# Reordering the start of a two-layer decoder trunk: gate sums, selector constants, weight loads and one norm-weight wait

### What does this kernel compute?

```python
def gated_deltanet_mixer(h, w_in, conv_w, a_log, dt_bias, norm_w, w_out):
    proj = h @ w_in
    qkv, z, b_logit, a_logit = jnp.split(proj, ...)
    qkv = jax.nn.silu(causal_depthwise_conv(qkv, conv_w))           # width 4
    q, k, v = jnp.split(qkv, [GDN_QK, 2 * GDN_QK], axis=-1)         # 8 key heads, 16 value heads, 128 each
    q, k = l2_normalize(q), l2_normalize(k)                         # repeated for 16 heads
    beta = jax.nn.sigmoid(b_logit)
    g = -jnp.exp(a_log) * jax.nn.softplus(a_logit + dt_bias)
    o = chunked_gated_delta_rule(q, k, v, g, beta)                  # chunks of 64, g cumulated in a chunk
    o = rms_norm(o, norm_w) * jax.nn.silu(z)
    return o.reshape(bsz, t, GDN_V) @ w_out

def short_conv_mixer(h, w_in, conv_w, w_out):
    u, b_gate, c_gate, z = jnp.split(h @ w_in, 4, axis=-1)
    y = b_gate * causal_depthwise_conv(c_gate * u, conv_w)          # width 3
    return (y * jax.nn.silu(z)) @ w_out

def reference(x, ...):                                              # x: (8, 2048, 1024) float32
    for i, mixer in enumerate([gated_deltanet_mixer, short_conv_mixer]):
        h = rms_norm(x, pre_norm_w[i])
        x = x + rms_norm(mixer(h, ...), post_norm_w[i])
    return x
```

### What was edited?

Five things move. PE waits for const_ready behind the two gate-sum matmuls instead of ahead of them. DVE signals `gates` before the level sums (E_l) and waits for the level rows by a semaphore of their own. On POOL, onehot and sel are built in the norm loop after the fifth tile (t == 4), and the level masks start one tile later. `loads` issues the second set of projection weights in step 1 instead of step 0, and the second gate weights in step 3 instead of step 0. In the output projection, DVE scales the first tile before it waits for the second layer's norm weight.

```diff
--- before.py
+++ after.py
@@ -423,11 +423,11 @@
                 if 10 <= t < 14:
                     css_one(0, t - 10)
             bg(NT - 1)
-            e.wait_ge(S("const_ready"), 1)
             e.wait_ge(S("graw_ready"), 1)
             gr2 = graw.rearrange("p a b -> p (a b)")
             mm(psum[:, LM, 0:256], Tri, gr2).then_inc(S("cum_done"), 1)
             mm(psum[:, LM, 256:512], onesF, gr2).then_inc(S("cum_done"), 1)
+            e.wait_ge(S("const_ready"), 1)
             for s in range(NW + 2):
                 w0, w1, w2 = s, s - 1, s - 2
                 if 0 <= w2 < NW:
@@ -774,7 +774,7 @@
             def ycopy(n, c):
                 e.wait_ge(S("yt_mm"), 2 * n + c + 1)
                 if n == 0 and c == 0:
-                    e.wait_ge(S("gates"), 1)
+                    e.wait_ge(S("E_l"), 1)
                     e.wait_ge(S("gnw2"), 1)
                 t0 = tok(n, c)
                 act(yT[:, 4 * grp(n):4 * grp(n) + 4, t0:t0 + 128],
@@ -1099,17 +1099,17 @@
             tt(f2(gl), f2(gl), fl(cg), ALU.subtract).then_inc(S("glsub"), 1)
             e.wait_ge(S("ga"), 5)
             tt(fl(clb), fl(cg), f2(lb), ALU.add)
-            stt(fl(nbeg), fl(beta), -1.0, f2(eg), ALU.mult, ALU.mult)
-            e.wait_ge(S("const_ready"), 1)
+            stt(fl(nbeg), fl(beta), -1.0, f2(eg), ALU.mult, ALU.mult).then_inc(S("gates"), 1)
+            e.wait_ge(S("gc"), 5)
+            e.wait_ge(S("level_rows"), 1)
             for lv in range(1, 7):
                 nk = 64 >> lv
                 if nk > 1:
                     i = e.tensor_reduce(out=E_l[:, lv:lv + 1], in_=eblk[lv], axis=mybir.AxisListType.X, op=ALU.add)
                 else:
                     i = e.tensor_copy(out=E_l[:, lv:lv + 1], in_=eblk[lv])
-            i.then_inc(S("gates"), 1)
-            e.wait_ge(S("gates"), 1)
-            e.wait_ge(S("gc"), 5)
+            i.then_inc(S("E_l"), 1)
+            e.wait_ge(S("E_l"), 1)
             for s in range(NW + 2):
                 w0, w1, w2 = s, s - 1, s - 2
                 if 0 <= w1 < NW:
@@ -1245,8 +1245,8 @@
                 stt(hn[t % 2], xs[t % 4][:], rsq[2][:, t:t + 1], wn[1][:], ALU.mult, ALU.mult).then_inc(S("hn_ready"), 1)
 
             e.wait_ge(S("wpost0"), 16)
+            out_scale(0, 0)
             e.wait_ge(S("wpre1"), 16)
-            out_scale(0, 0)
             for t in range(1, NT):
                 out_scale(0, t)
                 mid_norm(t - 1)
@@ -1467,12 +1467,13 @@
             sows = swout_d.rearrange("(j p) c -> p j c", p=128)
 
             def loads(s):
-                if s == 0 or s == 2:
+                if s == 1 or s == 2:
                     for i in range(8):
-                        weights(1 + s // 2, i)
-                if s == 0 or s == 5 or s == 10:
+                        weights(s, i)
+                g = {3: 1, 5: 2, 10: 3}.get(s)
+                if g:
                     for p in range(4):
-                        gate_weights(1 + s // 5, p)
+                        gate_weights(g, p)
 
             def refill(u):
                 if 88 <= u < 96:
@@ -1508,26 +1509,28 @@
                 if t == 3:
                     put(nm0[:], -1.0)
                     pick(nm0[:], nm0[:], [[-2, 64]], ALU.is_equal, 0.0, 0, 1)
-                if 4 <= t < 8:
-                    level_mask(t - 3)
+                if t == 4:
+                    for kh in range(2):
+                        put(onehot[kh][:], 0.0)
+                        for a in range(3):
+                            o2 = onehot[kh][:].rearrange("p (a b) -> p a b", a=2)
+                            pick(o2, o2, [[-1, 2], [0, 256]], NE, 1.0, -(32 * a + 2 * kh), 1)
+                    put(sel[:], 0.0)
+                    for a in range(3):
+                        pick(sel[:], sel[:], [[-1, 8], [0, 128]], NE, 1.0, -(32 * a + 4), 1)
+                if 5 <= t < 8:
+                    level_mask(t - 4)
                 if t >= 8:
                     carried(t - 8)
                 if 9 <= t < 13:
                     square(0, t - 9)
-            for lv in range(5, 7):
+            for lv in range(4, 7):
                 level_mask(lv)
             for lv in range(1, 7):
                 level_rows(lv)
-            put(emask[:], 0.0)
+            e.memset(emask[:], 0.0).then_inc(S("level_rows"), 1)
+            e.wait_ge(S("level_rows"), 1)
             pick(emask[:], emask[:], [[1, 128]], GE, -1.0e30, 0, -1)
-            for kh in range(2):
-                put(onehot[kh][:], 0.0)
-                for a in range(3):
-                    o2 = onehot[kh][:].rearrange("p (a b) -> p a b", a=2)
-                    pick(o2, o2, [[-1, 2], [0, 256]], NE, 1.0, -(32 * a + 2 * kh), 1)
-            put(sel[:], 0.0)
-            for a in range(3):
-                pick(sel[:], sel[:], [[-1, 8], [0, 128]], NE, 1.0, -(32 * a + 4), 1)
             e.wait_ge(S("gnw"), 16)
             e.tensor_scalar(out=gnw[:], in0=gnw[:], scalar1=128.0 ** 0.5, scalar2=0.0, op0=ALU.mult,
                             op1=ALU.add).then_inc(S("gnw2"), 1)
```

### What did one profiled run look like?

How to read it: one execution, slowest core, us unless ns; L and a number is a source line. 1 busy time by engine, 2 the same in 40 slices (tenths; PEclk the granted TensorE clock), 3 DMA queues, 4 the chain that set the end, 5 groups by cost and what they waited for, 6 DMA issues and landing times.

```text
span 1799.1 us, 43474 instructions; the slowest of 8 cores (1777.1 to 1799.1 us)
## 1 busy us (share of the span) xinstructions
PE 1573.8 (87%) x13500; PEld 880.4 (49%) x13500; DVE 1116.9 (62%) x1901; ACT 949.0 (53%) x1968; POOL 953.8 (53%) x1839
## 2 busy tenths in 40 slices
PE   2528898889889988889888858999999999999997
PEld 1315555555555555556555543444444444444443
DVE  1617988888888988898788752555343434444211
ACT  3716787778777887778777852333111111111121
POOL 5656767676677667776676642223333333333233
PEclk9859999999999999999999977888999999999998
DMA  9240300010000010110001505445553223131142
GB/s 202 71 70 2 49 2 2 2 25 2 2 2 2 2 26 2 26 26 2 2 2 25 73 1 146 123 118 121 85 76 48 32 40 48 24 47 24 69 154 106
DMA packets 33534, 84.76 MB, mean 47 GB/s; under 512 B 3872, under 2 KB 4128, under 8 KB 33312
## 3 DMA queue, kind: packets, MB, share of 16 engines
q0 software_dynamic: 20496, 37.82, 14.6%
q1 hardware_dynamic: 12816, 44.15, 7.9%
HBM read 103.00 MB, written 16.78 MB: 67 GB/s over the span
## 4 chain that ended last, share of the span: by engine, by line
PE 60%; issue 12%; DVE 11%; POOL 10%; ACT 3%; DMA 2%; POOLq 1%; DVEq 1%; SPq 0%; ACTq 0%
PE psum L220 58%; DVE cacc L983 4%; PE psum L221 2%; DVE AQ L984 2%; POOL sq L1359 2%; POOL bv L1428 1%; ACT ex L660 1%; DVE Mb L984 1%; DVE St L983 1%; POOL rk L1386 1%; DMA AQ<-x 1%; DMA wn<-pre_norm_w 1%; DVE yb L983 1%; DVE U L983 1%; ACT cacc L660 1%
## 5 line engine op out<-in xcount | busy, mean ns | idle before, releaser
L983 DVE SCALAR_TENSOR_TENSOR cacc<-psum,gcw,cacc 128x512 f32<-128x512 f32 x384 | 284.0, 746 | 26.4 <-ACT cacc L660 14.4
L220 PE MATMUL psum<-yT,scwa 128*128 128x512 bf16 x1024 | 225.7, 383 | 1.5 <-ACT yT L950 1.5
L220 PE MATMUL psum<-yT,gw 128*128 128x512 bf16 x1024 | 222.3, 379 | 0.0
L220 PE MATMUL psum<-hT,yT 128*128 128x512 bf16 x768 | 199.5, 407 | 7.1 <-DVE scrA L983 4.3
L660 ACT ACTIVATE scrB<-psum 128x512 f32<-128x512 f32 x64 | 38.2, 597 | 289.8 <-PE psum L220 289.8
L984 DVE TENSOR_TENSOR Mb<-psum,mask 128x512 bf16<-128x512 f32 x192 | 131.9, 687 | 65.1 <-PE psum L220 64.1
L983 DVE SCALAR_TENSOR_TENSOR U<-psum,E_l,U 128x512 bf16<-128x512 f32 x192 | 143.0, 745 | 31.8 <-PE psum L220 31.2
L984 DVE TENSOR_TENSOR sc_cu<-psum,scrA 128x512 f32<-128x512 f32 x64 | 44.3, 692 | 190.4 <-PE psum L220 187.4
L220 PEld LDWEIGHTS psum<-yT,scwa 128*128 128x128 bf16 x1024 | 100.8, 99 | 124.4 <-issue 11.8
L220 PEld LDWEIGHTS psum<-yT,gw 128*128 128x128 bf16 x1024 | 100.2, 98 | 120.8
L660 ACT ACT_TABLE_LOAD x101 | 129.6, 1283 | 33.0 <-PE psum L220 24.5
(11 more groups left out here) (172 smaller groups left out, 3612.0 us busy)
## 6 DMA issues: line engine op xcount, KB each, us to landing
xs<-x SPq DMA_DIRECT2D x16, 512.0 KB, 5.2
scwa<-w_sc POOLq DMA_DIRECT2D x32, 256.0 KB, 7.0
mid<-xs SPq DMA_DIRECT2D x16, 512.0 KB, 6.0
xs<-mid SPq DMA_DIRECT2D x16, 512.0 KB, 3.9
gw<-w_sc POOLq DMA_DIRECT2D x32, 256.0 KB, 6.6
out<-xs SPq DMA_DIRECT2D x16, 512.0 KB, 2.6
AQ<-x SPq DMA_DIRECT2D x8, 512.0 KB, 6.3
yT<-x SPq DMA_DIRECT2D x8, 512.0 KB, 7.9
```

The lines of the kernel that those rows point to most:

```text
L220: mm = lambda out, l, r, start=True, stop=True: e.matmul(out, lhsT=l, rhs=r, start=start, stop=stop)
L983: stt = lambda o, a, s, b, op0, op1: e.scalar_tensor_tensor(out=o, in0=a, scalar=s, in1=b, op0=op0, op1=op1)
```

### How fast was the old version?

| what | before |
|---|---|
| time, median of 3 | 1791.01 us (1790.48 to 1792.43) |
| profiled execution | 1800.64 us |
| its span, slowest core (3) | 1799.1 us |
| spans of the 8 cores | 1777.1 to 1799.1 us |
| PE / DVE / ACT / POOL busy | 87% / 62% / 53% / 53% |
| mean granted TensorE clock, core 3 | 0.938 |
| chain that ended last, by engine | PE 60%, issue 12%, DVE 11%, POOL 10%, ACT 3%, DMA 2% |

### What happened to the run time?

Change in run time: -1.2%.

The changed kernel takes 1767.99 us (median of 11 runs) against 1791.01 us before (11 runs), 23.0 us less. The ratio is 0.9875 with a 95% interval of 0.9853 to 0.9897; it leaves out executions in which one die showed a lower clock, three of the changed kernel's eleven (1815 to 1913 us). In the profiled execution of the kernel before, cores 2 and 3 had a mean granted clock of 0.937 and 0.938, the others 0.952 to 0.957, so its slowest core (3) is not the typical one. Where a stage of before and after is compared, core 6 is used in both, or the median of the eight cores.

A forecast was written before the change was run, and what follows sets the result against it. The prediction took GpSimd to set the pace between norm loop and first step, with TensorE waiting at the output projection. 1791.0 - 18.2 - 6.6 + 1.2 = 1767.4 us; it predicted 1767.5, range 1761.5 to 1774.

The forecast's parts named there:

- The step at the head: Between norm loop and first step: taking selectors, weight issues and level sums off the path ahead of the columns saves 18.2 us.
- 11.1 us constants: Ahead of the gate sums: onehot and sel moved behind the fifth tile, so the sums start near 91.3 us; 11.1 us.
- 6.5 issues: Ahead of the first step's columns: twelve weight issues of 4.39 and 2.12 us leave GpSimd's list there; 6.5 us.
- 0.6 level sums: Ahead of the first step's columns: the level sums no longer hold back the gates; about 0.6 us.
- a loss of 1 to 2 us: Norm loop, fifth tile: a core whose x lands earlier has less idle time for the selectors and loses 1 to 2 us.
- The way to no gain: Norm loop: moved picks all take 2.10 us a pair, loop slips 26 us, time about 1792; no separate chance given.
- The step at the output projection: Second stage: scaling the first tile before the second norm weight lands removes a wait and keeps the clock; 6.6 us less.
- TensorE's wait of 4.35 us: Output projection: TensorE waits for the first scaled tile, held back by the second norm weight; removal counted as 4.3 us.
- 2.3 us for matmuls at the lower clock: Output projection, next tile: takes 10.69 us against 8.40 later, its first matmuls at a lower granted clock; 2.3 us saved.
- The 1.2 us for the four issues in step 3: Pipeline step 3: the four moved weight issues may cost up to 2.1 us, counted as 1.2 us given back.

### Why was the prediction right, and which steps of it missed?

The prediction was 1767.5 us: 18.2 us less at the head, 6.6 us less at the output projection, and 1.2 us given back in step 3 of the pipeline. The kernel with all five moves took 1768.0 us against 1791.0. The step at the head was right in mechanism and size. The other two missed, and their errors nearly cancel: that the sum came out within 0.5 us, far below the 3 to 4 us by which the measured difference is uncertain, is in part luck.

**The main cause: GpSimd's list ahead of the first step's columns.** The columns (GpSimd's per-token scales) release the first step, and they stood behind some 11 us of selector constants and 6.5 us of weight issues in GpSimd's list. With all moves made their last operation starts at 101.4 instead of 119.7 us (median of the cores), 18.3 us earlier, against 18.2 predicted; the pipeline behind it keeps its length (955.0 and 953.7 us). GpSimd no longer sets the pace there: on core 6 it is done with its constants and waits 3.87 us for DVE's last gate. Made alone, the earlier selectors took 9.9 us off the time, the later issues 7.5 us, and the moved waits of TensorE and DVE 5.5 us.

**The parts do not add.** The three moves alone bring the columns 9.7, 7.0 and 4.7 us earlier, 21.4 in all, and together 18.3. With the selectors put back behind the loop and everything else kept, the kernel took 1772.2 us and the columns came 6.5 us later than with the full change, not 9.7: the other moves let the gates go ahead of the late constants. If the selectors and the issues keep their 9.7 and 7.0 us, 1.6 us of the 18.3 are left for the moved waits, against 4.7 us alone; no kernel was run that shows this share by itself. The prediction got the sum right by following the order of all work in GpSimd's list. Its split of it (11.1 us constants, 6.5 issues, 0.6 level sums) is a way along the list and not what each move gives.

**The selectors cost nothing behind the fifth tile.** The prediction had about 12 us of work fit into GpSimd's 10.8 us of idle time and what the old level mask took there, ending near 37 us, and allowed for a loss of 1 to 2 us on a core whose x tile lands earlier. The work ended at 36.5 us on core 6, with 5.3 us still idle, and on six other cores 1.3 to 2.0 us were left; on core 7 the next statistics followed the last selector directly. Built behind the seventh tile instead, the same work delayed the next inverse root by 7.1 us and the kernel took 1774.8 us. It is the idle stretch that makes it free, not the norm loop as such.

**The way to no gain did not come about.** The prediction's strongest rival supposed that every pick (GpSimd's operation that writes a selector's pattern) runs at the early pace of 2.10 us a pair, and gave about 1792 us (its slip of 26 us added to the predicted time is 1793.4). Only the first pick was slow (1.27 us, then 0.62 us each), because only the first meets an operation of DVE. The early pair was slow for one wait, and its time was taken for a pace.

**The step at the output projection had nearly the right size by the wrong mechanism.** The prediction counted TensorE's wait of 4.35 us and 2.3 us for matmuls at the lower clock, 6.6 us, from the slowest core, one of two that ran at a mean granted clock of 0.94. On the other cores the stage is not paced by TensorE: the loop of DVE's scaling, GpSimd's addition and ScalarE's statistics takes mostly 8.1 us a tile, and TensorE has slack. The time from the first scaled tile to the short convolution was 117.4 to 117.5 us (medians) in the three kernels that keep the old order here and make one of the other moves, and 117.5 with the new order made alone; only the two slower-clocked cores had 128.8 us, 8.9 us a tile, with TensorE busy throughout. What changed is when the first tile is scaled: 13.1 us behind the first matmul instead of 19.0 with this move alone, since DVE no longer waits for a weight that took 16.6 us to land (core 6). The reordering alone took 6.2 us off.

The clock rose, as predicted, on core 6. The two windows hold some 11 us around and behind the first scaled tile, before and then after (us, busy time of PE, PEld, DVE, ACT and POOL, granted clock, DMA share, GB/s):

```profile
1101.00:1112.00 11.00, 9.10 (x31) 3.63 (x32) 4.90 (x6) 2.61 (x6) 4.24 (x2) 0.69 0.12 48
```

```profile
1076.00:1087.00 11.00, 10.95 (x51) 4.96 (x51) 4.61 (x6) 2.97 (x8) 3.96 (x2) 1.00 0.63 195
```

With the reordering alone the clock was 1.00 there on all eight cores; with the full change it was so on four, and 0.82 to 0.87 on the others. But a TensorE with slack gives its faster matmuls to nobody. The kernel before shows it too. Its four cores with a clock of 0.70 to 0.85 in this stretch took 117.4 to 117.5 us to the short convolution, so the fall cost nothing. On the other two of the six (1 and 5) it came later, where the loop has less slack: the clock was 0.77 to 0.81 on core 1 from 1103 to 1111 us, the fourth tile came 9.0 us behind the third instead of 8.1, and the stretch took 118.4 to 118.5 us. The clock was worth up to 1.0 us on two cores, and the predicted 2.3 us were no term of the sum.

The wait for the weight is also not gone everywhere. With the full change the second tile waited for it on four of the eight cores, 1.1 to 2.0 us. From the first matmul to the short convolution the stage took 130.7 us (median) against 135.9 us before on the six cores at 0.95, so the term was worth 5.2 us in the changed kernel and not 6.6.

**The 1.2 us for the four issues in step 3 were not found.** The prediction had up to 2.1 us of them delay the pipeline. They fall into time in which GpSimd waits for TensorE: on core 6 that wait is 1.74 us before and 0.55 us with the issues ahead of it, and the operation behind it keeps its distance of 4.69 us to the one before the issues. The whole pipeline took 954.4 us behind the columns with the later issues made alone, and 954.8 to 955.0 us in the kernel before and in the two with only the selectors or only the waits moved, at a scatter of 952 to 957 us between cores.

**What stays open.** By the traces, 18.3 us at the head and 5.2 us at the output projection give 23.5 us, close to the 23.0 measured; the pipeline's 1.3 us between them lie within the scatter of the cores. The single gains by time (29.1 us) exceed the 23.0 us by more than the overlap in the columns (3.1 us). Each ratio is uncertain by about 0.2%, 3 to 4 us, and the slowest of eight cores is another one in each run, so the rest was not resolved. Why the clock stayed below 1.00 on four cores of the changed kernel was not tested.

### What carries over to other kernels?

When an engine other than the busy one gates a stage, write down everything in its list ahead of the gating operation: the late input may be there by order alone. Move that work into a stretch where the engine is idle for a reason of its own, check the length of the stretch on every core, and do not add the gains of several such moves. Where TensorE waits in a stage, first look at what paces the stage on a typical core and not only on the slowest: a wait of an engine with slack does not tell what its removal is worth. When a wait for a load is moved behind the first tile, look at the second tile on every core, as the load may hold that one.

### What did the runs show of the hardware?

A GpSimd pick that begins while DVE runs a scalar_tensor_tensor on two SBUF tensors waits for it. Timelines of core 6 of the changed kernel, DVE and then POOL:

```profile
25.13 1.28 DVE L983 SCALAR_TENSOR_TENSOR ex<-AQ,rstd,kq 128x1024 bf16<-128x1024 f32 x1 [2.15 <-POOL rstd L1324]
```

```profile
25.64 1.27 POOL L1286 TENSOR_SCALAR_AFFINE_SELECT onehot<-onehot 96x512 bf16<-96x512 bf16 x1 [0.20 <-POOL onehot L1292]
```

DVE ends at 26.41 us and the pick at 26.91, 0.5 us later, near the 0.62 us that a pick takes elsewhere. GpSimd's fill just ahead of it, which only writes, ran beside the same DVE operation from 25.13 to 25.44 and took its usual 0.52 us. The Trainium skill, page "SBUF — State Buffer", section "Who interferes with whom", states that a DVE instruction with two SBUF inputs contends with a GpSimd instruction that reads SBUF, and not with one that only writes it, and that the pair of ports they share is an exclusive lock. This trace agrees: 1.27 us against 0.62 us for the pick, and no delay of the fill.

The wait goes the other way in the output projection: DVE's normalisation of 128x1024 elements takes 1.29 us at best, with no addition of GpSimd beside it, and 3.39 us as a median, where it starts within 0.04 us of GpSimd's addition of 2.35 us (timelines of core 6 of after, DVE and then POOL).

```profile
1085.35 3.46 DVE L983 SCALAR_TENSOR_TENSOR sc_g<-xs,rsq,wn 128x1024 bf16<-128x1024 f32 x1
```

```profile
1085.38 2.34 POOL L1623 TENSOR_TENSOR xs<-xs,scrB 128x1024 f32<-128x1024 f32 x1 [4.80 <-DVE scrB L983]
```

The addition keeps its time, and DVE ends 1.09 us behind it, not far below the 1.29 us that it needs by itself. Where it began 0.39 us behind the addition (at 1149.83 us) it took 3.03 us and ended 1.07 us behind it. So the two run nearly one behind the other.
